# Attention stage of a hybrid decoder block: modulation sums behind the probabilities, x by token in two halves, ScalarE drains three of four panels

## The chip, the cores and the metric

One Trainium2 chip with 8 cores. Every core runs the same program on its own 64 tokens, with no exchange between them; each reads what it needs of the sequence (its window of 512 tokens) from HBM. The metric is device time in microseconds (us) of the slowest core, for one execution.

## The reference, cut to what matters

One layer on x (1, 512, 1024) and a conditioning vector c: two mixers side by side (a gated linear recurrence and attention with forget gates), merged, then a feed-forward part with a small convolution, and a last norm.

```python
mod = silu(c) @ w_ada + b_ada              # 6 x 1024 numbers: shift1, scale1, gate1, shift2, scale2, gate2
h = modulate(rmsnorm(x, g_norm1), shift1, scale1)
xr, gr, q, k, v, fl, mg = split(h @ w_in)
y_rnn = gelu(gr) * rg_lru(conv(xr))
y_attn = forgetting_attention(q, k, v, log_sigmoid(fl + b_fgate))     # 8 heads of 128
merged = g_r * (y_rnn @ w_proj_rnn) + g_a * (y_attn @ w_proj_attn)
x = x + gate1 * (merged @ w_out)
h = modulate(rmsnorm(x, g_norm2), shift2, scale2)
x = x + gate2 * ((gelu(conv(h @ w_gf)) * (h @ w_uf)) @ w_down)
out = modulate(rmsnorm(x, g_final), *split(silu(c) @ w_ada_final + b_ada_final))
```

All of it is float32.

## The kernel before, in words

The program is written engine by engine, with semaphores counted. The order of TensorE's results is one list, `panel_order` (line 109): each entry is a panel (name, number, and the engine that drains it out of its PSUM bank, A for ScalarE or D for VectorE). Panels take the 8 PSUM banks in turn, so a panel waits until the one eight places ahead of it is drained (`free_bank`, line 1299). Each draining engine goes through its panels in the order of the list; TensorE waits for a count (`wait_drained`, line 424).

Weights come in chunks of 1 MiB (128 partitions by 8 KB) in the order of `STREAM` (line 165), all issued by SyncE (line 471 and on) into a ring of slots; SyncE waits for the reader of the slot's old chunk before it issues the next. The wait holds everything behind it in its queue.

The modulation vectors past the first four groups are not made by TensorE. VectorE sums them: `ada_sum(i)` (line 907) multiplies the four 128x512 blocks of load i by the numbers of silu(c) and adds them up, one TENSOR_SCALAR or SCALAR_TENSOR_TENSOR for each block. There are 24 such sums. Their weights are loaded by GpSimd (`load_ada`, line 567), 1 MiB each, into two buffers: load i waits until sum i - 2 is done. So VectorE's place in its own row decides when a load is issued.

Attention is made for the core's own 64 tokens and 2 halo tokens. Keys are folded into the queries ("qw"), so that the scores ("s", five tiles: 0, 1, NT for the halo tokens, 2, 3) are products with h itself. For each tile VectorE adds the mask and takes the maximum (`scores_max`, line 1101), ScalarE makes the exponential (`exps`, line 778), VectorE divides by the sum (`normalise`, line 1111), TensorE turns the tile ("p_t", line 1506), and VectorE scales the result into p_t (`scale_p`, line 1125). The values are not projected by token either: TensorE first averages x by token with the probabilities ("pv", line 1515: 4 matmuls of 128x264 for each of 8 channel blocks, for each half of the heads), the drain applies norm and shift, and only then comes the product with the value weights ("o", line 1527). Panels pv 0 to 7 are the first half, then o 0, then pv 8 to 15, o 1, and the attention projection ("pa", line 1575).

x by token (`x_nat`, 2 MiB) lies where queries' weights and a copy of h lay before. SyncE may load it only when the last scores are made (panel s 3), line 505. `bcast` 0 (line 1364) turns the gate2 sums (0 to 15) into rows; it stands on TensorE between p_t and pv, and needs nothing that is late.

VectorE's row in the stage is written out at lines 1143 to 1181.

Of the kernel before, what the change touches and what calls it, by code (L numbers as in the profile page):

```python
# [33 lines left out]
T = 512  # L34
# [7 lines left out]
D = 1024  # L42
KD = D // P
# [36 lines left out]
NT = H // 2  # L80
HH2 = 2 * H
BANKS = 8
TILE_ORDER = (0, 1, NT, 2, 3)
# [25 lines left out]
def panel_order():  # L109
# [7 lines left out]
    for t in range(NR):  # L117
# [13 lines left out]
        if t in ADA_AT_TILE:  # L131
# [4 lines left out]
          ("s", 0, "D"), ("s", 1, "D"), ("s", NT, "D"), ("s", 2, "D"), ("s", 3, "D"), ("pr_halo", 0, "D"), ("pr", 0, "D")]  # L136
    o += [("p_t", t, "D") for t in range(NT + 1)]
    o += [("bcast", 0, "D")]
    o += [("pv", n, "AD"[n % 2]) for n in range(KD)]
    o += [("o", 0, "A")]  # L140
    o += [("pv", n, "AD"[n % 2]) for n in range(KD, 2 * KD)]

# [77 lines left out]
def build_program():  # L220
# [20 lines left out]
    with ctx:  # L241
        def sem(name):
            return ctx.enter_context(nc.semaphore(name))
# [140 lines left out]
        hi_done, lo_done = sem("hi_done"), sem("lo_done")  # L384
        mask_loaded, x_rows_loaded, nat_loaded = sem("mask_loaded"), sem("x_rows_loaded"), sem("nat_loaded")
        out_stored = [sem(f"out_stored{n}") for n in range(2)]
# [80 lines left out]
        def _(sp):  # L467
# [3 lines left out]
            for n, (name, c) in enumerate(STREAM):  # L471
# [30 lines left out]
                if (name, c) == ("xr", 1):  # L502
                    sp.dma_start(lru_w[:, :, :], lru_in).then_inc(lru_loaded, 16)
                    sp.dma_start(fgate[:, :, :], fgate_in).then_inc(fgate_loaded, 16)
                if (name, c) == ("pa", 2):
                    wait_panel(sp, "s", 3)
                    sp.dma_start(x_nat[:, :, :], x_nat_in).then_inc(nat_loaded, 16)
                    sp.dma_start(x_rows[:, :], x_rows_in).then_inc(x_rows_loaded, 16)
# [115 lines left out]
        def _(ae):  # L624
# [159 lines left out]
            def copy_pv(n):  # L784
                b = wait_panel(ae, "pv", n)
                half, k = divmod(n, KD)
                ae.activation(pv[half][:, k], ps[:, b, 0:HQ], ACT.Identity, scale=gs1[:, k:k + 1],
                              bias=mod[:, M_SH1 + k:M_SH1 + k + 1]).then_inc(act_drained, 1)
# [5 lines left out]
            for n, t in enumerate(TILE_ORDER):  # L794
                exps(n, t)
            for n in range(0, KD, 2):
                copy_pv(n)
            copy_o(0)
            for n in range(KD, 2 * KD, 2):
                copy_pv(n)  # L800
            copy_o(1)
# [76 lines left out]
        def _(ve):  # L878
# [270 lines left out]
            def bcast_rows(i, tile):  # L1149
                b = wait_panel(ve, "bcast", i)  # L1150
                ve.tensor_copy(tile[:, :], ps[:, b, :]).then_inc(dve_drained, 1)
# [11 lines left out]
            scores_max(2)  # L1163
            ada_sum(18)
            scores_max(3)
            normalise(3, 2)
            normalise(4, 3)
            branch_rnn()
            for t in range(NT + 1):
                scale_p(t)  # L1170
            bcast_rows(0, gate2_rows)
            ada_sum(19)
            for n in range(1, KD, 2):
                copy_pv(n)
                if n == KD - 1:
                    ada_sum(20)
            for n in range(KD + 1, 2 * KD, 2):
                copy_pv(n)
                if n < 2 * KD - 3:
                    ada_sum(21 + (n - KD) // 2)  # L1180
            ada_sum(23)


# [103 lines left out]
        def _(te):  # L1287
# [227 lines left out]
            def run_pv(n):  # L1515

                bank = free_bank("pv", n)
                half, k = divmod(n, KD)
                if k == 0:
                    wait_drained(te, "p_t", NT)  # L1520
                    te.wait_ge(nat_loaded, 16)
                for kb in range(NB):
                    ins = te.matmul(ps[:, bank, 0:HQ], x_nat[:, kb, P * k:P * k + P], p_t[:, kb, HQ * half:HQ * half + HQ],  # L1523
                                    start=kb == 0, stop=kb == NB - 1)
                ins.then_inc(panel_done, 1)
# [336 lines left out]
```

## Time and profile before

| what | us |
|---|---|
| median of 3 runs | 440.23 |
| the three runs | 437.78, 440.23, 458.51 |
| the profiled execution | 436.92 |
| its span, first to last instruction of the slowest core (core 0) | 435.2 |
| spans of the eight cores | 428.7 to 435.2 |

The span is the time in which instructions run; what lies around it, 1.7 us here, belongs to the execution. TensorE is busy in 93% of the span, but a matmul counts as busy at the half clock too.

### The profile page before, as it was taken

How to read it: one execution, taken by the hardware profiler on the slowest of the kernel's cores; microseconds unless marked ns; L12 is line 12 of the kernel's file. 1: busy time of each engine (PE TensorE's matmuls, PEld its weight loads, DVE VectorE, ACT ScalarE, POOL GpSimd, SP SyncE). 2: the span in 40 equal slices, each digit the busy share in tenths (PEclk: the TensorE clock that was granted, in tenths of full speed). 3: DMA queues.
4: the chain of work that ended last, by engine and by line, in shares of the span. 5: the costliest groups of instructions: out<-in, count | busy, mean ns of one | idle time of the engine just before them, and what ended most of it. 6: DMA issues, size and time to landing. Idle time of an engine off the chain costs nothing.

```text
span 435.2 us, 6235 instructions; the slowest of 8 cores (428.7 to 435.2 us)
## 1 busy us (share of the span) xinstructions
PE 405.7 (93%) x2044; PEld 212.5 (49%) x2044; DVE 216.8 (50%) x454; ACT 142.3 (33%) x231; POOL 23.7 (5%) x77
## 2 busy tenths in 40 slices
PE   1779999999999999999999989999999799999993
PEld 0234634444349999822654538885632422242331
DVE  0062776999899987542375573354020400028143
ACT  4141456957676892300611001010110200033220
POOL 6200000000000000000000100000000000000000
PEclk9969999999999999999899979999979699999997
DMA  7999999999645279999999999374499779999970
GB/s 206 300 316 341 327 339 345 335 342 325 232 151 194 98 218 320 338 335 341 338 340 344 344 327 320 145 283 190 154 306 331 271 248 305 340 345 344 338 303 24
DMA packets 18370, 123.41 MB, mean 284 GB/s; under 512 B 2058, under 2 KB 2570, under 8 KB 3876
## 3 DMA queue, kind: packets, MB, share of 16 engines
q1 hardware_dynamic: 14884, 97.86, 66.9%
q0 software_dynamic: 3456, 25.17, 16.9%
q8 instruction: 17, 0.28, 0.2%
q14 instruction: 13, 0.11, 0.1%
HBM read 122.76 MB, written 0.26 MB: 283 GB/s over the span
## 4 chain that ended last, share of the span: by engine, by line
PE 74%; DMA 16%; DVE 6%; issue 2%; ACT 1%; SPq 1%; DVEq 0%; ACTq 0%; POOLq 0%
PE ps L1390 17%; DMA ada_w<-w_ada 11%; PE ps L1312 11%; PE ps L1697 10%; PE ps L1523 7%; PE ps L1658 5%; DMA x_t_sb<-x_t 4%; PE ps L1400 4%; PE ps L1552 4%; PE ps L1464 3%; PE ps L1666 3%; DVE acc L923 2%; PE ps L1560 2%; PE ps L1373 2%; PE ps L1376 1%
## 5 line engine op out<-in xcount | busy, mean ns | idle before, releaser
L923 DVE SCALAR_TENSOR_TENSOR acc<-ada_w,c_pad,acc 128x512 f32<-128x512 f32 x84 | 63.0, 751 | 15.8 <-DMA ada_w<-w_ada 7.7
L1390 PE MATMUL ps<-h_t,w_ring 128*128 128x512 f32 x128 | 58.2, 608 | 0.0
L1390 PEld LDWEIGHTS ps<-h_t,w_ring 128*128 128x128 f32 x128 | 24.7, 194 | 31.1 <-issue 31.1
L1246 DVE TENSOR_SCALAR cv<-gf,vec_sb 128x64 f32<-128x64 f32 x24 | 5.9, 308 | 50.7 <-ACT gf L838 50.7
L1523 PE MATMUL ps<-p_t,x_nat_sb 128*128 128x264 f32 x128 | 30.1, 398 | 0.0
L1523 PEld LDWEIGHTS ps<-p_t,x_nat_sb 128*128 128x128 f32 x128 | 25.0, 197 | 6.0 <-issue 1.6
L571 POOL DMA_DIRECT2D ada_w<-w_ada x24 | 13.0, 542 | 257.8 <-DVE acc L923 230.9
L994 DVE SCALAR_TENSOR_TENSOR xc<-xr,vec_sb,xc 128x511 f32<-128x511 f32 (+2 forms) x30 | 22.5, 750 | 3.1
L1346 PE MATMUL ps<-w_ring,c_pad 128*32 128x512 f32 x64 | 11.0, 802 | 10.5 <-DMA w_ring<-w_ada 10.5
L1390 PE MATMUL ps<-x_t_sb,w_ring 128*128 128x512 f32 x32 | 16.8, 685 | 2.5 <-DVE x_t_sb L941 2.5
L1400 PE MATMUL ps<-xc,lru_w 128*128 128x512 f32 x40 | 19.0, 596 | 0.0
L1312 PEld LDWEIGHTS ps<-h_t,w_ring 128*128 128x128 f32 x160 | 18.1, 192 | 0.5 <-issue 0.5
L1312 PE MATMUL ps<-h_t,w_ring 128*128 128x96 f32 x160 | 18.2, 275 | 0.0
L1697 PE MATMUL ps<-w_ring,h 128*64 128x512 f32 x64 | 16.9, 650 | 0.0
L920 DVE TENSOR_SCALAR acc<-ada_w,c_pad 128x512 f32<-128x512 f32 x12 | 5.8, 481 | 22.0 <-DMA ada_w<-w_ada 22.0
L1312 PE MATMUL ps<-pv,w_ring 128*128 128x96 f32 x128 | 14.7, 276 | 0.9 <-DVE pv L1140 0.9
L1658 PE MATMUL ps<-w_ring,h_t 128*64 128x512 f32 x64 | 15.5, 605 | 0.0
L1312 PEld LDWEIGHTS ps<-pv,w_ring 128*128 128x128 f32 x128 | 14.4, 192 | 2.1 <-issue 2.1
L1140 DVE TENSOR_SCALAR pv<-ps,small,mod 128x264 f32<-128x264 f32 x8 | 4.4, 551 | 21.4 <-PE ps L1523 21.4
L1312 PEld LDWEIGHTS ps<-h_t,w_once 128*128 128x128 f32 x128 | 14.5, 192 | 0.5 <-issue 0.5
L1312 PE MATMUL ps<-h_t,w_once 128*128 128x96 f32 x128 | 14.6, 275 | 0.0
L1464 PE MATMUL ps<-q_t,w_ring 128*128 128x96 f32 x128 | 14.5, 275 | 0.0
(282 smaller groups left out, 608.3 us busy)
## 6 DMA issues: line engine op xcount, KB each, us to landing
ada_w<-w_ada POOLq DMA_DIRECT2D x24, 1024.0 KB, 11.7
w_ring<-w_ada SPq DMA_DIRECT2D x8, 1024.0 KB, 16.7
w_ring<-w_mg SPq DMA_DIRECT2D x8, 1024.0 KB, 11.2
w_ring<-w_uf SPq DMA_DIRECT2D x8, 1024.0 KB, 13.4
w_late<-w_gf SPq DMA_DIRECT2D x6, 1024.0 KB, 15.0
w_ring<-w_gf SPq DMA_DIRECT2D x6, 1024.0 KB, 16.9
w_ring<-w_down SPq DMA_DIRECT2D x6, 1024.0 KB, 26.6
w_late<-w_down SPq DMA_DIRECT2D x6, 1024.0 KB, 28.4
```

Source lines behind the costliest of these rows:

```text
L571: pool.dma_start(ada_w[i % ADA_RING][:, :, :].rearrange("p k n -> p (k n)"), ada2_in[i])\
L923: ve.scalar_tensor_tensor(a, w[:, j], c_pad[:, k, 0:1], a, ALU.mult, ALU.add).then_inc(ada_part, 1)
L994: ins = ve.scalar_tensor_tensor(y_[:, d:T], x_[:, 0:T - d], tap(d), y_[:, d:T], ALU.mult, ALU.add)
L1312: ins = te.matmul(ps[:, bank, col:col + W], weight(name, tile0 + k), rhs(k), start=k == 0, stop=k == k_tiles - 1)
L1390: ins = te.matmul(ps[:, bank, :], weight("xr", KD * t + k), rhs(k), start=k == 0, stop=k == KD - 1)
L1400: te.matmul(ps[:, bank, :], lru_w[:, 2 * t + which], xc[t % 3][:, :], start=True, stop=True)\
L1464: ins = te.matmul(ps[:, bank, Q * j:Q * j + W], weight("kt", KD * h + 4 * half + j), tiles_of(q_flat)(h), start=True, stop=True)
L1523: ins = te.matmul(ps[:, bank, 0:HQ], x_nat[:, kb, P * k:P * k + P], p_t[:, kb, HQ * half:HQ * half + HQ], start=kb == 0, stop=kb == NB - 1)
L1552: ins = te.matmul(ps[HALF * s:HALF * s + OWN, own_bank, :], tokens[:, k, HALO:Q], w[:, T * (2 * kk + s):T * (2 * kk + s) + T], start=c == ...
L1658: ins = te.matmul(ps[HALF * (r % 2):HALF * (r % 2) + OWN, own_banks[r // 2], :], gate_tokens[name](k, HALO, Q), w[:, cols:cols + T], start ...
L1666: ins = te.matmul(ps[TG * g:TG * g + TG, halo_bank, :], gate_tokens[name](k, 0, TG), w[:, T * g:T * g + T], start=c % KD == 0, stop=last)
L1697: ins = te.matmul(ps[HALF * s:HALF * s + OWN, bank, :], tokens(k), w[:, T * (2 * kk + s):T * (2 * kk + s) + T], start=k == 0, stop=k == k_ ...
```

## The change

Three edits in the attention stage.

1. VectorE's row. Sum 18 stood between the maxima of tiles 2 and 3; it now stands behind the probabilities, their scaling and the gate2 rows. Sums 20 to 23 are set anew between the drains of pv. `scale_p` goes in the order of the score tiles, and so do the panels p_t on TensorE; TensorE waits for the last of these (tile 3) and not for NT.
2. SyncE's row. x by token comes in two loads of 1 MiB, channels 0 to 511 and 512 to 1023, each with its semaphore; panel pv 0 waits for the first, pv 4 for the second. The place of these loads moves from behind chunk 2 of the attention projection to behind chunk 1.
3. ScalarE drains panels 0, 1, 2, 4, 5, 6 of each eight pv panels, VectorE 3 and 7. Before, they took turns.

```diff
@@ panel_order
-    o += [("p_t", t, "D") for t in range(NT + 1)]
+    o += [("p_t", t, "D") for t in TILE_ORDER]
     o += [("bcast", 0, "D")]
-    o += [("pv", n, "AD"[n % 2]) for n in range(KD)]
+    o += [("pv", n, "AAAD"[n % 4]) for n in range(KD)]
     o += [("o", 0, "A")]
-    o += [("pv", n, "AD"[n % 2]) for n in range(KD, 2 * KD)]
+    o += [("pv", n, "AAAD"[n % 4]) for n in range(KD, 2 * KD)]
@@ SyncE
-                if (name, c) == ("pa", 2):
+                if (name, c) == ("pa", 1):
                     wait_panel(sp, "s", 3)
-                    sp.dma_start(x_nat[:, :, :], x_nat_in).then_inc(nat_loaded, 16)
+                    for i in range(2):
+                        sp.dma_start(x_nat[:, :, T * i:T * i + T], x_nat_in[:, :, T * i:T * i + T]).then_inc(nat_loaded[i], 16)
                     sp.dma_start(x_rows[:, :], x_rows_in).then_inc(x_rows_loaded, 16)
@@ ScalarE, the same for the second half
-            for n in range(0, KD, 2):
-                copy_pv(n)
+            for n in range(KD):
+                if n % 4 < 3:
+                    copy_pv(n)
@@ VectorE
             ada_sum(17)
             scores_max(2)
-            ada_sum(18)
             scores_max(3)
             normalise(3, 2)
             normalise(4, 3)
             branch_rnn()
-            for t in range(NT + 1):
+            for t in TILE_ORDER:
                 scale_p(t)
             bcast_rows(0, gate2_rows)
+            ada_sum(18)
             ada_sum(19)
-            for n in range(1, KD, 2):
-                copy_pv(n)
-                if n == KD - 1:
-                    ada_sum(20)
-            for n in range(KD + 1, 2 * KD, 2):
-                copy_pv(n)
-                if n < 2 * KD - 3:
-                    ada_sum(21 + (n - KD) // 2)
+            copy_pv(3)
+            ada_sum(20)
+            copy_pv(7)
+            ada_sum(21)
+            ada_sum(22)
+            copy_pv(11)
             ada_sum(23)
-
+            copy_pv(15)
@@ TensorE, run_pv
                 if k == 0:
-                    wait_drained(te, "p_t", NT)
-                    te.wait_ge(nat_loaded, 16)
+                    wait_drained(te, "p_t", TILE_ORDER[-1])
+                if half == 0 and k % 4 == 0:
+                    te.wait_ge(nat_loaded[k // 4], 16)
```

VectorE before, from the probabilities to the second half of pv; `acc` rows with `ada_w` are the modulation sums, `pv` rows the drains (`pv_71` is the first half of the heads, `pv_72` the second):

```order
L1133 TENSOR_TENSOR p_t<-ps,small 128x32x2 [waits panel_done]
L1151 COPY gate_rows<-ps 128x512 [waits panel_done]
L923 SCALAR_TENSOR_TENSOR acc_128<-ada_w_130,c_pad,acc_128 128x512 [waits ada_loaded1,ada_part]
L923 SCALAR_TENSOR_TENSOR acc_128<-ada_w_130,c_pad,acc_128 128x512 [waits ada_part] x3
L1140 TENSOR_SCALAR pv_71<-ps,small,mod 128x264 [waits panel_done] x4
L920 TENSOR_SCALAR acc_126<-ada_w_129,c_pad 128x512 [waits ada_loaded0,panel_done]
L923 SCALAR_TENSOR_TENSOR acc_126<-ada_w_129,c_pad,acc_126 128x512 [waits ada_part] x3
L1140 TENSOR_SCALAR pv_72<-ps,small,mod 128x264 [waits panel_done]
```

VectorE in the changed kernel, the same stretch:

```order
L1154 COPY gate_rows<-ps 128x512 [waits panel_done]
L923 TENSOR_SCALAR acc_128<-ada_w_129,c_pad 128x512 [waits ada_loaded0,panel_done]
L926 SCALAR_TENSOR_TENSOR acc_128<-ada_w_129,c_pad,acc_128 128x512 [waits ada_part] x3
L926 SCALAR_TENSOR_TENSOR acc_128<-ada_w_130,c_pad,acc_128 128x512 [waits ada_loaded1,ada_part]
L926 SCALAR_TENSOR_TENSOR acc_128<-ada_w_130,c_pad,acc_128 128x512 [waits ada_part] x3
L1143 TENSOR_SCALAR pv_71<-ps,small,mod 128x264 [waits panel_done]
L923 TENSOR_SCALAR acc_126<-ada_w_129,c_pad 128x512 [waits ada_loaded0,panel_done]
L926 SCALAR_TENSOR_TENSOR acc_126<-ada_w_129,c_pad,acc_126 128x512 [waits ada_part] x3
L1143 TENSOR_SCALAR pv_71<-ps,small,mod 128x264 [waits panel_done]
```

Sum 18 (the first two `acc_128` rows) now stands behind the gate2 rows, and sum 20 (`acc_126`) between the drain of panel 3 and that of panel 7 where it stood behind panel 7.

SyncE before; `w_pa` are the chunks of the attention projection, `panel_done` ahead of `x_nat` is the wait for the last scores:

```order
L501 DMA w_ring_150<-w_pa 128x2048 [waits pr_chunk_done]
L501 DMA w_ring_151<-w_pa 128x2048 [waits pr_chunk_done]
L507 DMA x_nat_sb<-x_nat 128x4096 [waits panel_done]
L508 DMA x_rows<-x_rows 128x512
L501 DMA w_late_155<-w_pa 128x2048 [waits panel_done]
```

SyncE in the changed kernel:

```order
L501 DMA w_ring_150<-w_pa 128x2048 [waits pr_chunk_done]
L508 DMA x_nat_sb<-x_nat 128x4x512 [waits panel_done]
L508 DMA x_nat_sb<-x_nat 128x4x512
L509 DMA x_rows<-x_rows 128x512
L501 DMA w_ring_151<-w_pa 128x2048 [waits pr_chunk_done]
L501 DMA w_late_155<-w_pa 128x2048 [waits panel_done]
```

Chunk 2 of the projection (`w_ring_151`) went behind x by token and its wait. A half of x by token is four runs of 512 numbers (2 KB) for each partition, where the whole was one run of 4096.

## Rows read from the trace of the kernel before

**Rows 1.** Cores: span, mean granted TensorE clock (1 is full speed).

```profile
core 0: 435.2 us, clock 0.954
core 4: 434.9 us, clock 0.959
```

**Rows 2.** Chain of waits, core 0: start us, us, what ran or was waited for.

```profile
235.79 12.67 DMA ada_w<-w_ada
248.63 0.50 DVE acc L920
...
251.60 0.75 DVE prob L1106
...
255.04 1.16 PE ps L1512 x8
...
258.10 1.91 PE ps L1376 x4
260.01 15.66 PE ps L1523 x64
...
276.57 7.36 PE ps L1312 x64
```

**Rows 3.** Timeline, core 0, TensorE: start, us, engine, line; idle before and releaser.

```profile
251.18 1.09 PE L1512 MATMUL ps<-ident,prob 128*128 128x128 f32 x8
253.94 0.63 PE L1512 MATMUL ps<-ident,prob 128*128 128x128 f32 x4 [1.67 <-DVE prob L1115]
255.04 0.63 PE L1512 MATMUL ps<-ident,prob 128*128 128x128 f32 x4 [0.48 <-DVE prob L1115]
...
259.94 15.71 PE L1523 MATMUL ps<-p_t,x_nat_sb 128*128 128x264 f32 x64
276.57 7.36 PE L1312 MATMUL ps<-pv,w_ring 128*128 128x96 f32 x64 [0.91 <-DVE pv L1140]
283.76 14.43 PE L1523 MATMUL ps<-p_t,x_nat_sb 128*128 128x264 f32 x64
```

**Rows 4.** Timeline, core 4, TensorE.

```profile
250.96 2.16 PE L1512 MATMUL ps<-ident,prob 128*128 128x128 f32 x16
...
254.40 1.08 PE L1376 MATMUL ps<-acc,ones 128*64 128x512 f32 x4
259.31 15.99 PE L1523 MATMUL ps<-p_t,x_nat_sb 128*128 128x264 f32 x64 [3.83 <-DMA x_nat_sb<-x_nat]
```

**Rows 5.** Timeline, core 0, SyncE's queue.

```profile
245.73 0.33 SPq L507 DMA_DIRECT2D x_nat_sb<-x_nat  x1
```

**Rows 6.** DMA issues, core 0, 245 to 246.5 us: KB, us from issue to landing.

```profile
x_nat_sb<-x_nat SPq DMA_DIRECT2D x1, 2048.0 KB, 12.5
x_rows<-x_rows SPq DMA_DIRECT2D x1, 256.0 KB, 15.9
```

**Rows 7.** Timeline, core 0, ScalarE.

```profile
263.29 0.57 ACT L787 ACTIVATE pv<-ps,mod,small 128x264 f32<-128x264 f32 x1 [9.25 <-PE ps L1523]
```

**Rows 8.** Timeline, core 0, VectorE.

```profile
260.12 0.69 DVE L1151 COPY gate_rows<-ps 128x512 f32<-128x512 f32 x1 [1.51 <-PE ps L1376]
...
275.76 0.55 DVE L1140 TENSOR_SCALAR pv<-ps,small,mod 128x264 f32<-128x264 f32 x1 [3.01 <-PE ps L1523]
```

**Rows 9.** Timeline, core 0, GpSimd: the issue of load 20.

```profile
252.24 0.57 POOL L571 DMA_DIRECT2D ada_w<-w_ada  x1 [6.28 <-DVE acc L923]
```

**Rows 10.** DMA issues at 252, 264 and 279 us: loads 20, 21, 22.

```profile
ada_w<-w_ada POOLq DMA_DIRECT2D x1, 1024.0 KB, 11.4
...
ada_w<-w_ada POOLq DMA_DIRECT2D x1, 1024.0 KB, 11.9
...
ada_w<-w_ada POOLq DMA_DIRECT2D x1, 1024.0 KB, 7.1
```

**Rows 11.** Windows, core 0: stretch, VectorE busy, granted clock, DMA share, GB/s.

```profile
250.00:274.00 24.00, 13.03 (x23) 0.86 1.00 327
```

**Rows 12.** Windows, core 4: stretch, TensorE busy, granted clock, DMA share, GB/s.

```profile
262.00:263.00 1.00, 1.00 (x5) 0.81 1.07 328
263.00:264.00 1.00, 1.00 (x6) 1.00 1.02 254
```

More of the change, by code:

```diff
@@ L384, in build_program @@
         hi_done, lo_done = sem("hi_done"), sem("lo_done")
-        mask_loaded, x_rows_loaded, nat_loaded = sem("mask_loaded"), sem("x_rows_loaded"), sem("nat_loaded")
+        mask_loaded, x_rows_loaded, nat_loaded = sem("mask_loaded"), sem("x_rows_loaded"), [sem(f"nat_loaded{n}") for n in range(2)]
         out_stored = [sem(f"out_stored{n}") for n in range(2)]
@@ L795, in _ @@
                 exps(n, t)
-            for n in range(0, KD, 2):
-                copy_pv(n)
+            for n in range(KD):
+                if n % 4 < 3:
+                    copy_pv(n)
             copy_o(0)
-            for n in range(KD, 2 * KD, 2):
-                copy_pv(n)
+            for n in range(KD, 2 * KD):
+                if n % 4 < 3:
+                    copy_pv(n)
             copy_o(1)
@@ L1168, in _ @@
             branch_rnn()
-            for t in range(NT + 1):
+            for t in TILE_ORDER:
                 scale_p(t)
             bcast_rows(0, gate2_rows)
+            ada_sum(18)
             ada_sum(19)
-            for n in range(1, KD, 2):
-                copy_pv(n)
-                if n == KD - 1:
-                    ada_sum(20)
-            for n in range(KD + 1, 2 * KD, 2):
-                copy_pv(n)
-                if n < 2 * KD - 3:
-                    ada_sum(21 + (n - KD) // 2)
+            copy_pv(3)
[4 more added lines that the diff above has]
+            copy_pv(11)
             ada_sum(23)
+            copy_pv(15)
             b = wait_panel(ve, "pa_halo", 0)
```

## The prediction

> **What bounds the kernel now.** I read the cores first. Core 0 is the slowest and core 4 is 0.3 us behind it [rows 1], so a gain has to reach both. The question for any edit is which gap of TensorE, or which stretch at half clock, it touches. The chain of waits of core 0 [rows 2] answers it around 250 us. A load of modulation weights lands at 248.5 us, VectorE runs one modulation sum on it (first operation at 248.63), only then the score maximum of the last tile at 251.60, and TensorE gets its last two transposes at 255.04. In TensorE's own order of time [rows 3] this is two gaps, 1.67 and 0.48 us, ahead of the transposes, and then work at the lower clock: the second part of the broadcast (line 1376) takes 1.91 us in the chain [rows 2] where core 4 ran the same matmuls in 1.08 [rows 4]. The averages over the token blocks ("pv", line 1523) begin at about 260.0 us and take 15.7 us, where the second half of them takes 14.4 us [rows 3]. Then 0.91 us of waiting for the last drain, and the value product ("o", line 1312) begins at 276.57 [rows 2, 3].
>
> Core 4 shows what stands behind that wait [rows 4]. It had no gap before its transposes (16 matmuls in a row from 250.96) and ended the broadcast at 255.5 us, but then stood still for 3.83 us until x by token had landed, and began pv at 259.31. Both hurdles therefore end at nearly the same time, and the change removes both.
>
> **The change part by part.** I add times on core 0.
>
> Modulation sum 18 behind the probabilities. VectorE is free for the last maximum as soon as the panel is there. SyncE waits for that same panel to issue x by token, and did so at 245.73 [rows 5], so the panel was ready then. Maximum, exponential and scaling take 255.04 - 251.60 = 3.4 us [rows 2], so the last probabilities are ready at about 249.2, before TensorE reaches the transposes at 251.18 [rows 3]. The 1.67 and 0.48 us go. TensorE then runs like core 4: from 250.96 to 255.48 there [rows 4], so from 251.18 to 255.7 here, against 260.0 before. That is 4.3 us earlier, and with no gap ahead of it I take pv at the full clock, 14.4 us, so its last panel is done at 270.1.
>
> The order of the transposes (halo tile third instead of last) is the same work, and costs nothing.
>
> x by token in two halves. It was issued at 245.73 and took 12.5 us [rows 5, 6]. Now one chunk of the attention projection (1 MiB, "pa" 2) is issued behind it and not ahead, and pv waits only for the first MiB. Bounds: from below, half of 12.5 us less the chunk that is gone, some 4 to 6 us; from above, x_rows is the nearest row with runs of 2 KB: issued right behind x by token, some 246.1, and landed 15.9 us later at 262.0, which is 3.8 us behind the x by token that landed at 258.2, for a quarter MiB [rows 5, 6]. Four times that is 15 us. That row had a modulation load beside it all the time; the new halves have about one MiB of such loads left beside them and then none until 260. I take 7 us, so 253 for the first half and 257 for the second. pv needs them at 255.7 and 7.2 us later. Hidden, with 2.7 us to spare. The chunk that moves back is read at 312 us; hidden.
>
> For the same stretch the Trainium skill, "DMA: Bandwidth & Descriptors", section "Queues, rings and completion order", says that each DMA engine takes turns between its queues packet by packet. The x_rows row agrees: a queue with small pieces got a small share. By that rule the 2 KB pieces of the halves would lose to the load on the other queue only as long as that load lasts.
>
> ScalarE drains three of four panels. One drain takes 0.57 us on ScalarE [rows 7] and 0.55 us on VectorE [rows 8], a panel comes every 14.4 / 8 = 1.8 us, and ScalarE has nothing else there. So the engine that drains costs nothing, and the last panel of each half (numbers 7 and 15) is VectorE's before and after.
>
> Modulation sums between the drains. Here I see the price. In VectorE's new row the copy of panel 3 is followed by sum 20, and only then by the copy of panel 7, which the value product waits for. Before, sum 20 stood behind panel 7. Sum 20 needs load 20, and GpSimd issues load 20 only when sum 18 has freed the buffer: two buffers, so load n waits for sum n - 2. Sum 18 has moved:
> - broadcast done 255.7; its copy starts 0.1 later and takes 0.7 (260.12 behind 260.01 before [rows 2, 8]), so sum 18 starts at 256.4 to 256.5;
> - from the start of sum 18 to the issue of load 20 it took 252.24 - 248.63 = 3.6 us [rows 2, 9], so the issue is at 260.0;
> - landing: load 20 took 11.4 us and load 21 11.9 us, beside a busy SyncE queue [rows 10]. The DMA engines were full from 250 to 274 us [rows 11], and the same bytes have to move now, so they are full again until about then. Load 20 lands at 260.0 + 11.4 to 11.9 = 271.4 to 271.9. Bounds: 7.1 us was the duration with idle DMA ahead of it (load 22 [rows 10]), and 12.7 the longest near here [rows 2];
> - sum 20 takes 3.0 us to the next operation (248.63 to 251.60 [rows 2]) after 0.2 us of start, and from the copy of panel 7 to the value product it is 276.57 - 275.76 = 0.8 us [rows 3, 8]. So the value product starts 4.0 us after the landing, at 275.4 to 275.9, against 276.57 before.
>
> Of 4.3 + 1.3 + 0 = 5.6 us won ahead of the last panel (start of pv, and its clock), 1 us is left: TensorE waits from 270.1 to 275.6, 5.5 us, for a drain that stands behind a load. Queued behind the waiting sum on VectorE are the copy of panel 7 and sum 21; TensorE waits for the first of them and nobody for the second.
>
> The clock. After its gap of 3.83 us core 4 ran pv in 15.99 us instead of 14.43 [rows 3, 4], and the granted clock of 262 to 263 us was still 0.81 on the way up to 1.00 [rows 12]: 1.56 us lost. A gap of 5.5 us ahead of the value product should cost about the same. Bounds: nothing (the 0.91 us gap before 276.57 cost nothing), and 7.4 us if the whole product ran at half clock. I take 1.6.
>
> The Trainium skill, "TensorE: Matmul & The Clock Gate", section "What's actually happening", says that the throttled state is the default and activity releases it. It speaks against this change, since the change joins two short gaps to one long one. By the rule the half clock comes back after the new gap, which is the term above.
>
> Behind the value product nothing changes: load 22 is issued at about 276 with idle DMA and is there before sum 22, and panels 11 and 15 come when their loads have long landed (12 us after the start of the product and later).
>
> Sum on core 0: start of the value product -1.0 us (-0.7 to -1.2), clock +1.6, together +0.6 us. On core 4 the broadcast ends at 255.5 too, so its value product starts at about 275.4, against 259.31 + 15.99 + 0.9 = 276.2: -0.8 + 1.6 = +0.8. The profiled execution took 436.92 us with a span of 435.2 us; with +0.6 it is 437.5. The runs shown gave 437.78, 440.23 and 458.51. Leaving out the last, the mean of the two and of the profiled execution is 438.3 us, so I put the new time at 439.0. That is no change: a difference under 2% (8.8 us) is about what a measurement of this kernel can't tell from none.
>
> **The rivals.**
> A: load 20 is back in time. If it lands by 267 (7 us after its issue), the copy of panel 7 isn't held, the value product starts at 270.1 + 0.9 = 271.0, 5.6 us earlier, and the clock stays up: 438.3 - 5.6 = 432.7 us. For it: by 250 us the GpSimd queue is empty and SyncE's transfers run ahead alone for 10 us. Against: the bytes are the same, and at the rate of before [rows 11] they end at about 274 us. Chance 0.2.
> B, slower: the long gap costs more than in core 4. If TensorE stays at half clock for the whole value product, it takes 7.4 us more instead of 1.6: 438.3 - 1.0 + 7.4 = 444.7 us. It decides at the first matmuls behind the gap: is the clock back inside the product or behind it. For it: the gap is longer than any that the rows show here, and core 0's broadcast and pv ran slow though the gaps were under 2 us. Against: core 4 recovered within some 4 us. Chance 0.12.
> C, the change doesn't do what it says: the halves of x, in pieces of 2 KB, arrive as slowly as x_rows did, 15 us each MiB. Then pv starts at 261 instead of 255.7, panel 4 waits for the second half, and the product starts 5 us or more later than before: 444 us or more. Against: the load beside it is nearly over. Chance 0.06.
>
> **How the numbers follow.** Forecast 0.62, within 436.5 to 441.5 by itself (landing 271 to 273, clock 0 to 3 us). A 0.2, B 0.12, C 0.06. The range takes in A and most of B, 432 to 443.5 us. Faster by over 2% would need 8.8 us, more than A gives: 0.03. Slower by over 2%: only the ends of B and C, 0.04. Within 2%: 0.93.
>
> **What would show it.** Right: no gap ahead of the transposes, pv from about 255.7 at full clock, sum 20 waiting on its load until about 271.6, the copy of panel 7 right behind it, a gap of 5 to 6 us ahead of the value product and half a clock in its first microseconds. Wrong: sum 20 starting without a wait, or the value product before 272 us (A); the product longer than 10 us (B); pv waiting for x by token after 256 us (C). What would make it wrong altogether: another core or another stage deciding the end by more than the 0.3 us that part cores 0 and 4.

## The result, and the profile after

The changed kernel took 440.7 us (median of 21 runs, 439.5 to 441.89), the kernel before 440.08 us (median of 21, 436.93 to 497.32). The ratio of new to old is 1.0041, with a 95% interval of 1.0026 to 1.0055: about 1.8 us slower, and far inside the 2% that I called no change. The forecast was 439.0 us in a range of 432 to 443.5: the time is in the range, but the forecast lay a little under the median shown ahead of it, and the time went up.

In part of the executions some cores are granted a lower clock over a long stretch and take longer (7 of the 14 executions of e4 and e10 below, none of the 11 of the kernel before on the same chip), so the ratio is taken without such executions, and every "mean span" below is the mean over the cores with a mean granted clock of 0.95 or more alone.

The profiled execution took 439.85 us. Its cores (span, mean granted clock):

```profile
core 0: 431.5 us, clock 0.974
core 1: 436.3 us, clock 0.959
core 2: 436.3 us, clock 0.959
core 3: 432.6 us, clock 0.970
core 4: 429.5 us, clock 0.977
...
core 6: 438.1 us, clock 0.955
```

Core 0 was the slowest before [rows 1] and is now 3.7 us shorter; core 6 is now the slowest. Which core is the slowest changes from one execution to the next: over the 21 runs of the changed kernel each of the eight but core 4 was. TensorE's order of time on core 6, in the columns of [rows 3]:

```profile
250.84 1.09 PE L1513 MATMUL ps<-ident,prob 128*128 128x128 f32 x8
251.86 0.42 PE L1513 MATMUL ps<-ident,prob_halo 16*128 16x16 f32 x4
252.21 1.09 PE L1513 MATMUL ps<-ident,prob 128*128 128x128 f32 x8
253.23 1.07 PE L1374 MATMUL ps<-row_const,ident 10*64 10x512 f32 x4
254.24 1.08 PE L1377 MATMUL ps<-acc,ones 128*64 128x512 f32 x4
255.24 14.51 PE L1525 MATMUL ps<-p_t,x_nat_sb 128*128 128x264 f32 x64
276.66 10.10 PE L1313 MATMUL ps<-pv,w_ring 128*128 128x96 f32 x64 [6.91 <-DVE pv L1143]
```

The two gaps ahead of the transposes and the wait for x by token are gone; the broadcast runs at full clock (1.08 us, against 1.91 in [rows 2]); the first half of pv takes 14.51 us where it took 15.71 and 15.99 [rows 3, 4]. Then TensorE waits 6.91 us for a drain, and the value product takes 10.10 us where it took 7.36 [rows 3]. What it waited for stands in VectorE's row of core 6, with GpSimd's issue of load 20 and the transfer itself:

```profile
256.04 0.48 DVE L923 TENSOR_SCALAR acc<-ada_w,c_pad 128x512 f32<-128x512 f32 x1
256.62 5.88 DVE L926 SCALAR_TENSOR_TENSOR acc<-ada_w,c_pad,acc 128x512 f32<-128x512 f32 x7
262.74 0.55 DVE L1143 TENSOR_SCALAR pv<-ps,small,mod 128x264 f32<-128x264 f32 x1 [0.24 <-PE ps L1525]
272.89 0.49 DVE L923 TENSOR_SCALAR acc<-ada_w,c_pad 128x512 f32<-128x512 f32 x1 [9.59 <-DMA ada_w<-w_ada]
273.48 2.46 DVE L926 SCALAR_TENSOR_TENSOR acc<-ada_w,c_pad,acc 128x512 f32<-128x512 f32 x3
275.86 0.55 DVE L1143 TENSOR_SCALAR pv<-ps,small,mod 128x264 f32<-128x264 f32 x1
```

```profile
259.64 0.57 POOL L572 DMA_DIRECT2D ada_w<-w_ada  x1 [14.02 <-DVE acc L926]
```

```profile
ada_w<-w_ada POOLq DMA_DIRECT2D x1, 1024.0 KB, 12.7
```

Read upward: the drain of panel 7 at 275.86 stands behind sum 20; sum 20 stood 9.59 us for load 20; load 20 took 12.7 us from 259.64; and its issue waited for sum 18, which now runs from 256.04. Core 6's clock (stretch; TensorE busy; granted clock behind the POOL column):

```profile
271.00:272.00 1.00, 0.00 (x0) 0.00 (x0) 0.00 (x0) 0.00 (x0) 0.00 (x0) 1.00 0.83 287
272.00:273.00 1.00, 0.00 (x0) 0.00 (x0) 0.11 (x1) 0.00 (x0) 0.00 (x0) 0.58 0.98 369
...
277.00:278.00 1.00, 1.00 (x6) 1.00 (x6) 0.59 (x1) 0.00 (x0) 0.03 (x1) 0.50 0.97 270
...
281.00:282.00 1.00, 1.00 (x6) 1.00 (x6) 0.00 (x0) 0.00 (x0) 0.53 (x1) 0.50 0.08 33
282.00:283.00 1.00, 1.00 (x9) 1.00 (x9) 0.00 (x0) 0.00 (x0) 0.00 (x0) 0.80 0.79 90
283.00:284.00 1.00, 1.00 (x11) 1.00 (x11) 0.00 (x0) 0.00 (x0) 0.00 (x0) 1.00 0.15 57
```

The clock falls to 0.50 (1.2 GHz) in the gap and comes back at 282 to 283 us, some 5.8 us after the product began: 6 or 7 matmuls in a microsecond instead of 11.

One core of one execution misleads here, so this table takes the same rows from all eight, before and after (start of the first half of pv; start and length of the value product; start of the second half; us):

| core | pv | product | took | second half |
|---|---|---|---|---|
| 0 | 259.94, 255.24 | 276.57, 275.18 | 7.36, 9.14 | 283.76, 284.15 |
| 1 | 256.03, 252.87 | 273.62, 274.24 | 7.36, 10.66 | 280.81, 284.74 |
| 2 | 256.01, 253.19 | 273.10, 274.32 | 7.36, 10.64 | 280.29, 284.80 |
| 3 | 258.78, 255.87 | 275.34, 276.30 | 7.36, 9.10 | 282.54, 285.24 |
| 4 | 259.31, 252.44 | 276.22, 273.18 | 7.36, 9.11 | 283.41, 282.13 |
| 5 | 258.21, 252.50 | 276.53, 272.64 | 7.36, 9.38 | 283.73, 281.86 |
| 6 | 256.24, 255.24 | 273.32, 276.66 | 7.36, 10.10 | 280.51, 286.59 |
| 7 | 260.65, 250.67 | 278.26, 273.04 | 7.36, 9.71 | 285.45, 282.58 |
| mean | 258.15, 253.50 | 275.37, 274.45 | 7.36, 9.73 | 282.56, 284.01 |

In the mean pv starts 4.6 us earlier, the product 0.9 us earlier, it takes 2.4 us longer, and the second half starts 1.4 us later. The gap ahead of the product is 5.4 to 7.9 us, 6.4 in the mean. The mean of the eight spans rose by 1.4 us too (432.1 to 433.5), so in the mean nothing behind that point is won or lost.

On single cores it is. The first eight matmuls of the output projection stand some 40 us behind the start of the second half. Here they are on core 0 before and after, and on core 6 before and after:

```profile
323.89 3.60 PE L1552 MATMUL ps<-w_once,merged 128*64 128x512 f32 x8
322.71 1.94 PE L1554 MATMUL ps<-w_once,merged 128*64 128x512 f32 x8
319.07 1.94 PE L1552 MATMUL ps<-w_once,merged 128*64 128x512 f32 x8
326.64 3.68 PE L1554 MATMUL ps<-w_once,merged 128*64 128x512 f32 x8
```

Where they take more than 3 us, the granted clock was at 0.50 (core 0 before from 322 to 326 us, core 6 after from 324 to 330). That stretch came on cores 0, 3 and 4 before and on cores 1, 2, 6 and 7 after; those seven take 151.2 to 151.6 us from the start of the second half to the end of their span, the other nine 147.4 to 148.8. So core 0's second half starts 0.4 us later and its span is 3.7 us shorter, and of the 9.3 us that core 6 lost 6.1 lie ahead of that point and 3.2 behind it. What sets the stretch off on one core and not on another was not tested.

### The profile page after: what moved, and what is told of

The parts are those of the page before. It is cut to its first block, busy times and chain, and to the rows that moved or that the text cites. A ratio compares the mean times of both kernels' runs of the same rounds, so it can differ in the third digit from the quotient of the medians.

```text
span 438.1 us, 6236 instructions; the slowest of 8 cores (429.5 to 438.1 us)
## 1 busy us (share of the span) xinstructions
PE 403.7 (92%) x2044; PEld 213.7 (49%) x2044; DVE 215.3 (49%) x450; ACT 144.3 (33%) x235; POOL 23.6 (5%) x77
## 4 chain that ended last, share of the span: by engine, by line
PE 85%; DMA 7%; DVE 3%; issue 2%; SPq 1%; ACT 1%; DVEq 0%; ACTq 0%; POOLq 0%
PE ps L1391 17%; PE ps L1313 11%; PE ps L1699 10%; PE ps L1660 8%; PE ps L1554 6%; PE ps L1668 5%; DMA x_t_sb<-x_t 4%; PE ps L1401 4%; PE ps L1465 3%; PE ps L1525 3%; DMA ada_w<-w_ada 3%; PE ps L1562 3%; PE ps L1502 2%; PE ps L1503 2%; PE ps L1504 2%
## 5 line engine op out<-in xcount | busy, mean ns | idle before, releaser
L1525 PE MATMUL ps<-p_t,x_nat_sb 128*128 128x264 f32 x128 | 28.9, 387 | 0.0
L1313 PE MATMUL ps<-pv,w_ring 128*128 128x96 f32 x128 | 17.5, 306 | 6.9 <-DVE pv L1143 6.9
L1313 PEld LDWEIGHTS ps<-pv,w_ring 128*128 128x128 f32 x128 | 17.2, 222 | 8.1 <-issue 8.1
L1391 PE MATMUL ps<-x_t_sb,w_ring 128*128 128x512 f32 x32 | 15.9, 655 | 3.2 <-DVE x_t_sb L944 3.2
L788 ACT ACTIVATE pv<-ps,mod,small 128x264 f32<-128x264 f32 x12 | 6.9, 571 | 26.5 <-PE ps L1525 26.5
```

The lines of the kernel that those rows point to most:

```text
L1313: ins = te.matmul(ps[:, bank, col:col + W], weight(name, tile0 + k), rhs(k), start=k == 0, stop=k == k_tiles - 1)
L1391: ins = te.matmul(ps[:, bank, :], weight("xr", KD * t + k), rhs(k), start=k == 0, stop=k == KD - 1)
```

## The experiments

My theory: the first two edits free the start of pv and its clock; the order of VectorE's row (sum 20 ahead of the drain of panel 7) gives all of it back, because load 20 is issued late. The rival reasons were a slow x by token, ScalarE's drains, and something else of the new order. Each mean span below stands beside that of the kernel before on the same chip, 431.5 to 431.8 us in all four sets of runs (28 to 88 cores each); (n) is the number of cores. The changed kernel's own 21 runs have 435.0 (168). They come from another set of runs, so the step from 431.7 to 435.0 can hold a difference between chips; the paired ratio (+1.8 us) and the pair of profiles (+1.4 us) are the better measures of the change.

| kernel | mean span (n) | against before |
|---|---|---|
| e1_sum20_behind | 426.2 (36) | -5.5 |
| e2_two_sums_ahead | 440.2 (36) | +8.5 |
| e3_sum18_early | 424.9 (32) | -6.8 |
| e9_drains_first | 425.6 (36) | -6.1 |
| e4_bcast_fill | 425.3 (36) | -6.4 |
| e10_early_and_first | 425.9 (56) | -5.8 |
| e8_x_whole | 429.4 (34) | -2.4 |
| e5_sum18_alone | 428.8 (46) | -3.0 |
| e6_halves_alone | 425.6 (26) | -6.2 |
| e7_drains_alone | 431.7 (38) | -0.1 |
| e11_sum20_again | 425.9 (18) | -5.6 |
| e12_halves_again | 424.9 (12) | -6.6 |

**e1_sum20_behind**: the changed kernel with one line moved.

```diff
             copy_pv(3)
-            ada_sum(20)
             copy_pv(7)
+            ada_sum(20)
             ada_sum(21)
```

> The changed kernel with one edit: on VectorE sum 20 stands behind the drain of panel 7 and not ahead of it. Theory (the value product is held by a drain that stands behind the load of sum 20, and then runs at half clock): the wait of 5.4 to 7.9 us ahead of the first value product goes down to 0.9 us, the product takes 7.4 us and not 9.1 to 10.7. But sum 23 still stands ahead of the drain of panel 15, and its load landed at 289 to 294 us in the changed kernel: the second value product, which could start at about 293 us, may be held until sum 23 is done, up to 298 us, with half a clock behind the wait. So 433 to 438 us, a ratio to the kernel before of 0.985 to 0.995. Rival (the time went elsewhere: the halves of x by token, ScalarE's drains, or the clock behind 320 us): the wait shrinks and the time stays at a ratio of 1.00 to 1.005.

Core 0, TensorE:

```profile
252.89 14.51 PE L1525 MATMUL ps<-p_t,x_nat_sb 128*128 128x264 f32 x64
268.66 7.36 PE L1313 MATMUL ps<-pv,w_ring 128*128 128x96 f32 x64 [1.27 <-DVE pv L1143]
```

and VectorE, where the drain no longer waits for a load and sum 20 still does:

```profile
267.86 0.55 DVE L1143 TENSOR_SCALAR pv<-ps,small,mod 128x264 f32<-128x264 f32 x1 [6.92 <-PE ps L1525]
269.92 0.48 DVE L923 TENSOR_SCALAR acc<-ada_w,c_pad 128x512 f32<-128x512 f32 x1 [1.51 <-DMA ada_w<-w_ada]
```

The gap is 1.27 us, the product takes 7.36, and the mean span is 5.5 us below before. The line costs 8.8 us of mean span against the changed kernel (another set of runs), and 5.5 + 1.8 = 7.3 us by the paired numbers; the rows give the 5.2 us that the gap is longer (6.4 in the mean against 1.27) plus 2.4 of clock, 7.5 us. So it costs about 7 to 9 us, more than the other edits bring.

**e2_two_sums_ahead**: the opposite.

```diff
             ada_sum(20)
-            copy_pv(7)
             ada_sum(21)
+            copy_pv(7)
```

> The changed kernel with sum 21 moved ahead of the drain of panel 7 too, so that the drain waits for loads 20 and 21. Theory: load 21 landed at about 277.5 us in the changed kernel, its sum is over at 281, so the first value product starts at 281.5 to 282 us and not at 272.6 to 276.7: 5 to 8 us later, and the end moves by as much, 446 to 449 us, a ratio of 1.012 to 1.02. Rival (TensorE is not on the path there, something later decides): under 2 us more than the changed kernel.

Core 1:

```profile
254.36 14.51 PE L1525 MATMUL ps<-p_t,x_nat_sb 128*128 128x264 f32 x64
280.87 9.30 PE L1313 MATMUL ps<-pv,w_ring 128*128 128x96 f32 x64 [12.00 <-DVE pv L1143]
```

The gap doubled to 12 us, the product started where sum 21 let the drain go (280.87 us here, where I had 281.5 to 282), and the mean span went up. The price of the clock didn't grow with the gap: the product took 9.2 to 9.7 us behind gaps of 11.8 to 12.8 us on the eight cores, and 9.10 to 10.66 behind the 5.4 to 7.9 us of the changed kernel.

**e3_sum18_early**: sum 20 stays ahead of the drain, but sum 18 goes in front of the recurrent branch's products, so that load 20 is issued earlier.

```diff
+            ada_sum(18)
             branch_rnn()
...
             bcast_rows(0, gate2_rows)
-            ada_sum(18)
             ada_sum(19)
```

> The changed kernel with sum 18 moved ahead of the rest of the recurrent branch's gates (branch_rnn), into 3 us in which VectorE waits for TensorE; sum 20 stays ahead of the drain of panel 7. Theory: sum 18 runs at 248.8 to 251.9 us, load 20 is issued at 252.4 instead of 259.6 and lands by 265, so sum 20 is done before panel 7 is there and the wait of TensorE goes down to about 1 us though the order is unchanged. The scaling of the probabilities ends about 1.5 us later, so pv starts up to 1 us later. The first value product at 270.5 to 271.5 us, time 433 to 437, ratio 0.985 to 0.995. Rival (the position ahead of the drain costs by itself, whenever the load was issued): still 4 us of wait ahead of the product, ratio 1.00.

Core 0, VectorE and then TensorE:

```profile
262.65 0.49 DVE L923 TENSOR_SCALAR acc<-ada_w,c_pad 128x512 f32<-128x512 f32 x1 [1.74 <-DMA ada_w<-w_ada]
263.24 2.46 DVE L926 SCALAR_TENSOR_TENSOR acc<-ada_w,c_pad,acc 128x512 f32<-128x512 f32 x3
267.48 0.55 DVE L1143 TENSOR_SCALAR pv<-ps,small,mod 128x264 f32<-128x264 f32 x1 [1.77 <-PE ps L1525]
```

```profile
252.89 14.48 PE L1525 MATMUL ps<-p_t,x_nat_sb 128*128 128x264 f32 x64 [0.42 <-DVE p_t L1136]
268.28 7.36 PE L1313 MATMUL ps<-pv,w_ring 128*128 128x96 f32 x64 [0.92 <-DVE pv L1143]
```

Load 20 is issued at 249.47, 3.4 us ahead of the start of pv, and takes 12.7 us, no less than before; in the changed kernel it was issued at 259.64, 4.4 us behind the start of pv on cores 0 and 6. Against the start of pv the issue is some 8 us earlier; the rest of the difference is that this core is 2.4 us ahead as a whole. Sum 20 is over before panel 7 is ready, although it stands ahead of its drain as in the changed kernel. So the place in the row does no harm by itself: the harm is that the issue of its load hangs on sum 18. The price is 0.42 us of waiting for the scaled probabilities.

**e9_drains_first**: each drain ahead of the sums that it stood behind.

```diff
             copy_pv(3)
-            ada_sum(20)
             copy_pv(7)
+            ada_sum(20)
             ada_sum(21)
-            ada_sum(22)
             copy_pv(11)
-            ada_sum(23)
+            ada_sum(22)
             copy_pv(15)
+            ada_sum(23)
```

> The changed kernel with VectorE's row as drain 3, drain 7, sums 20 and 21, drain 11, sum 22, drain 15, sum 23: no load between TensorE and a drain that it waits for. Theory: both value products start 0.9 us behind their last panel, at about 270.6 and 293 us, both in 7.4 us. That is 6 us earlier than in the kernel before at the first product and 10 us at the second... less what isn't there: the second half is 22 us behind the first in any case, so 6 us in all, 432 to 434 us, ratio 0.984 to 0.989. The difference to the version that moves sum 20 alone is what sum 23 held. Rival (the gain is given back later, where the weights for the output and the feed-forward part are late): the products start as said but the time is above 436.

Core 0's gap is 1.27 us and its product takes 7.36; the mean span is 425.6, against 426.2 for e1. The sums that still stand ahead of panels 11 and 15 in e1 hardly hold anything; core 1 of e1 waited 0.44 us ahead of the second value product, and no other core did. That part of my expectation for e1 was a miss.

**e4_bcast_fill**: e9 with the gate2 broadcast between panel 7 and the value product, to fill the wait for the drain.

```diff
-    o += [("bcast", 0, "D")]
     o += [("pv", n, "AAAD"[n % 4]) for n in range(KD)]
+    o += [("bcast", 0, "D")]
...
-            bcast_rows(0, gate2_rows)
             ada_sum(18)
...
             copy_pv(7)
+            bcast_rows(0, gate2_rows)
```

> All drains ahead of the sums, and the gate2 broadcast (2 us of TensorE, nobody waits for it) moved from ahead of pv to the gap between panel 7 and the first value product. Theory: pv waits only for the scaled probabilities and x by token, so it begins up to 0.8 us earlier, and the broadcast fills the 0.9 to 1.3 us of waiting ahead of the value product: spans of undisturbed cores 1.5 to 2 us under those of the version with all drains first (mean 425.6), so 423.5 to 424.5 us. Rival (x by token isn't there yet, as on core 2 of two earlier versions, which waited 0.3 and 0.8 us): a gap ahead of pv with half a clock behind it eats the gain, mean 425 to 427.

Core 0:

```profile
254.85 14.48 PE L1525 MATMUL ps<-p_t,x_nat_sb 128*128 128x264 f32 x64 [1.21 <-DVE p_t L1136]
269.26 1.07 PE L1374 MATMUL ps<-row_const,ident 10*64 10x512 f32 x4
270.26 1.08 PE L1377 MATMUL ps<-acc,ones 128*64 128x512 f32 x4
271.27 7.38 PE L1313 MATMUL ps<-pv,w_ring 128*128 128x96 f32 x64
```

The gap ahead of the product is filled, but what the broadcast had covered comes out ahead of pv: 1.21 us for the scaled probabilities. The mean span is within 0.3 us of e9's: nothing won by the fill, and my 423.5 to 424.5 us was a miss. The ratio to the kernel before is 0.9859 (0.9808 to 0.9911), from two of its six executions (431.3 and 430.81 us); the median of all six is 442.57 us, above the 437.12 of the kernel before, so the ratio speaks for those two alone.

**e10_early_and_first**: e9 with sum 18 in e3's place.

```diff
+            ada_sum(18)
             branch_rnn()
...
-            ada_sum(18)
             ada_sum(19)
```

> All drains ahead of the sums, and sum 18 ahead of the gates of the recurrent branch (as in the version with sum 18 early). Theory: either remedy alone takes the wait ahead of the value product away, so both together add nothing to the better one: mean span of undisturbed cores 424.5 to 425.5 us (424.9 and 425.6 for the two alone). Rival (late modulation sums held something behind the attention too): 423 us or less.

The ratio is 0.9826 (0.9785 to 0.9867), the fastest version measured with an interval, from four of its eight runs, at 429.13 to 430.1 us; the interval reaches to both sides of 0.98, so a gain of over 2% isn't shown. Its mean span is no lower than that of e3, e6 or e9; what is narrower is the spread of the cores (422.6 to 428.5).

Three kernels build on the kernel before, each with one edit alone.

**e5_sum18_alone**: sum 18 behind the gate2 rows and the new order of the transposes; x by token and the drains as before, sum 20 behind the drain of panel 7.

```diff
             scores_max(2)
-            ada_sum(18)
             scores_max(3)
...
-            for t in range(NT + 1):
+            for t in TILE_ORDER:
                 scale_p(t)
             bcast_rows(0, gate2_rows)
+            ada_sum(18)
             ada_sum(19)
```

> The kernel before with one part of the change: sum 18 behind the probabilities and the gate2 rows, and the transposes and their scaling in the order of the score tiles; sum 20 stays behind the drain of panel 7, drains take turns, x by token comes whole. Theory: the two gaps ahead of the transposes go, but x by token then lands last, at 256 to 259 us, as it did on cores 2, 4 and 6 before, so TensorE has one gap of 2.5 to 4 us ahead of pv and loses up to 1.7 us of clock behind it. pv begins 0 to 1.5 us earlier than before: ratio 0.996 to 1.002. Rival (the gaps ahead of the transposes are what costs): the time falls by 4 us, ratio 0.990.

Core 1:

```profile
258.50 16.16 PE L1523 MATMUL ps<-p_t,x_nat_sb 128*128 128x264 f32 x64 [2.94 <-DMA x_nat_sb<-x_nat]
275.73 7.36 PE L1312 MATMUL ps<-pv,w_ring 128*128 128x96 f32 x64 [1.07 <-DVE pv L1140]
```

The second hurdle shows: 2.94 us for x by token and 1.65 us of clock. TensorE waited 0.3 to 4.2 us for x by token on seven of the eight cores and not at all on core 3, and pv started 2.5 us earlier than before in the mean. The edit brings 3.0 us of mean span alone. That is more than the 0 to 1.5 us that I expected, and less than the 4 us of the rival.

**e6_halves_alone**: x by token in halves, issued ahead of chunk 2 of the projection; the sums and the drains as before.

```diff
-                if (name, c) == ("pa", 2):
+                if (name, c) == ("pa", 1):
                     wait_panel(sp, "s", 3)
-                    sp.dma_start(x_nat[:, :, :], x_nat_in).then_inc(nat_loaded, 16)
+                    for i in range(2):
+                        sp.dma_start(x_nat[:, :, T * i:T * i + T], x_nat_in[:, :, T * i:T * i + T]).then_inc(nat_loaded[i], 16)
```

> The kernel before with one part of the change: x by token in two halves ahead of chunk 2 of the attention projection. Theory: x is there by 252 to 254 us, but the last probabilities still wait for sum 18. With one load less on SyncE's queue, load 18 lands at about 245 us and not 248.5 (as in the changed kernel, where it landed at 244.5 to 245.5), so the sum is over before the last scores are made, and this part alone takes away most of the wait ahead of the transposes too: pv begins at 254 to 256 us, the first value product at 270 to 272 us, ratio 0.985 to 0.992. Rival (only both parts together remove the wait, as forecast by the two hurdles): the wait ahead of the transposes stays at 1 to 2 us and the ratio is 0.996 to 1.002.

Sum 18 stands ahead of the last maximum as before. Core 0, which had the gaps ahead of the transposes [rows 3], VectorE and then TensorE:

```profile
243.84 0.49 DVE L921 TENSOR_SCALAR acc<-ada_w,c_pad 128x512 f32<-128x512 f32 x1 [0.85 <-DMA ada_w<-w_ada]
250.79 1.97 PE L1513 MATMUL ps<-ident,prob 128*128 128x128 f32 x16
```

Core 2, which had waited 3.22 us for x by token, VectorE and then TensorE:

```profile
241.54 0.48 DVE L921 TENSOR_SCALAR acc<-ada_w,c_pad 128x512 f32<-128x512 f32 x1 [1.69 <-DMA ada_w<-w_ada]
242.13 2.46 DVE L924 SCALAR_TENSOR_TENSOR acc<-ada_w,c_pad,acc 128x512 f32<-128x512 f32 x3
244.51 0.74 DVE L1107 SCALAR_TENSOR_TENSOR prob<-ps,small,mask_sb 128x512 f32<-128x512 f32 x1
```

```profile
251.78 14.48 PE L1525 MATMUL ps<-p_t,x_nat_sb 128*128 128x264 f32 x64 [0.28 <-DVE p_t L1134]
267.17 7.36 PE L1313 MATMUL ps<-pv,w_ring 128*128 128x96 f32 x64 [0.91 <-DVE pv L1141]
```

This edit alone brings 6.2 us, about as much as any version with all of them. On core 0 the 16 transposes run in one piece, and on core 2 sum 18 starts 1.8 us earlier than on the same core before (243.31, behind a wait of 3.91 us), the last maximum follows at 244.51, and pv has its data. Over the eight cores VectorE waits 0.9 to 2.4 us for load 18, where it waited 2.8 to 5.8 before, and no core has a gap ahead of the transposes, where five had one; none waits for x by token, where five did. The halves can't be what brought load 18 forward: on seven of the eight cores sum 18 has already started when x by token is issued (243.84 against 245.35 us on core 0). What is left is chunk 2 of the attention projection, which no longer stands ahead of x by token on SyncE's queue. For x by token itself the record doesn't tell the place from the halves. So one edit to SyncE's row takes away both hurdles of the kernel before.

**e7_drains_alone**: ScalarE drains three of four panels; the sums stay behind panel 7.

```diff
-    o += [("pv", n, "AD"[n % 2]) for n in range(KD)]
+    o += [("pv", n, "AAAD"[n % 4]) for n in range(KD)]
...
+            copy_pv(3)
+            copy_pv(7)
+            ada_sum(20)
+            ada_sum(21)
+            ada_sum(22)
+            copy_pv(11)
+            ada_sum(23)
+            copy_pv(15)
```

> The kernel before with one part of the change: ScalarE drains three of four pv panels, and VectorE's sums stand as drain 3, drain 7, sums 20, 21, 22, drain 11, sum 23, drain 15. Theory: a drain costs 0.57 us on either engine against a panel of 1.8 us, so no effect, ratio 0.998 to 1.002; if anything sum 22 holds drain 11, for which nobody waits. Rival (a second drain in a row on ScalarE holds a bank): gaps inside pv, ratio above 1.003.

The mean span is 431.7 us, no effect. Core 0 has the old hurdle (4.56 us for x by token, pv 17.29 us) and then a gap of 1.27 us.

**e8_x_whole**: e1 with x by token whole again and behind chunk 2.

```diff
-                if (name, c) == ("pa", 1):
+                if (name, c) == ("pa", 2):
                     wait_panel(sp, "s", 3)
-                    for i in range(2):
-                        sp.dma_start(x_nat[:, :, T * i:T * i + T], x_nat_in[:, :, T * i:T * i + T]).then_inc(nat_loaded[i], 16)
+                    sp.dma_start(x_nat[:, :, :], x_nat_in).then_inc(nat_loaded, 16)
```

> The version with sum 20 behind the drain of panel 7, with x by token whole and in its old place behind chunk 2 of the attention projection. Theory: pv waits for x by token until 256 to 259 us, 3 to 4 us later than with the halves, with up to 1.7 us of clock behind the gap: spans 3 to 5 us longer than in the version with the halves, ratio to the kernel before 0.995 to 1.002. Rival (the halves don't matter): spans as in the version with the halves, ratio 0.985 to 0.989.

Core 0:

```profile
255.84 16.17 PE L1524 MATMUL ps<-p_t,x_nat_sb 128*128 128x264 f32 x64 [2.89 <-DMA x_nat_sb<-x_nat]
273.43 7.36 PE L1312 MATMUL ps<-pv,w_ring 128*128 128x96 f32 x64 [1.42 <-DVE pv L1142]
```

429.4 us: the second edit is worth 3.2 us on e1. It can't be told from this whether the halves or the earlier place matter; no kernel had one without the other.

**e11_sum20_again** and **e12_halves_again**: e1 and e6 again, on another chip.

> The changed kernel with sum 20 behind the drain of panel 7, once more on another chip, for a ratio of whole runs. Theory: mean span of undisturbed cores 426 us again (before 431.7, the changed kernel 435.0), so the ratio to the kernel before is 0.983 to 0.990. Rival (the mean over cores fell but the slowest core, which sets the time, did not): ratio above 0.995.

> The kernel before with the halves of x by token alone, once more on another chip, for a ratio of whole runs. Theory (this part alone brings nearly all that the change could bring, since the missing chunk also brings load 18 in time): mean span of undisturbed cores 425 to 426.5 us again, ratio 0.983 to 0.990, the same as the version with sum 20 behind the drain. Rival: the first measurement, on few undisturbed cores, was too good; ratio above 0.992.

Neither gave a ratio of whole runs. The mean spans are 425.9 (18) and 424.9 (12) against 431.5 (28) for the kernel before: -5.6 and -6.6 us, as the first time. So the gain of e1 and of e6 is shown by spans of cores, and for the time of a whole run it is not shown.

## Why the prediction was right and where it was wrong

What the first two edits free: right. No gap ahead of the transposes, no wait for x by token, pv from 255.24 us on core 0 (I had 255.7) in 14.51 us at the full clock. On core 0 the first half landed 8.0 us after its issue and the second 12.0 (I had 7 and 11). They have less to spare than my 2.7 us on some cores: core 6 of e4 waited 1.91 us for the first half, and its pv took 16.16 us. And I took the two hurdles for two causes, each with its own remedy; e6 shows that one edit takes away both.

ScalarE's drains at nothing: right (e7).

The price of sum 20: the mechanism held in each link, and e1 and e3 show it from two sides. Sum 18 started at 256.04 on cores 0 and 6 (I had 256.4), load 20 was issued at 259.64 (260.0) and took 11.3 us on core 0, 12.7 on core 6 and 13.7 on core 7 (I had 11.4 to 11.9, with 12.7 as the bound). Core 0's product started at 275.18, just before my 275.4 to 275.9; core 4's at 273.18, 2.2 us before my 275.4, as its pv started 3 us before the 255.5 that I took for it. In the mean of the cores the start moved by -0.9 us, where I had -0.8 to -1.0.

The term that failed is the clock: the cost of half clock behind the gap. I took 1.6 us from a gap of 3.83 us on core 4, for a gap that I put at 5.5 us. It cost 1.78 us on core 0, 2.4 in the mean and 3.3 on cores 1 and 2. The sum of the steps is -0.9 + 2.4 = +1.5 us, where I had +0.6 to +0.8, and that is what the pair of profiles (+1.4) and the ratio (+1.8) show. The Trainium skill, "TensorE: Matmul & The Clock Gate", section "What's actually happening", says that the throttled state is the default and activity releases it; the granted clock of core 6 agrees (0.50 from within the gap until 282 us, with TensorE busy from 276.66), and by that rule the term had its right sign.

Three faults lie beside it. I took 438.3 as the base, a mean of three executions under the median shown, so that a forecast of a small loss stood as a number below that median: against the 440.23 us shown, 439.0 says faster, and the time went up. I weighed cores 0 and 4, the slowest of one execution, which had most to win; cores 1, 2 and 6 had started the product at 273.1 to 273.6 us and now start it at 274.2 to 276.7. And I wrote that nothing changes behind the value product. In the mean that held, but a core's span moved by 3 to 4 us with the stretch at half clock near 325 us, which came on three cores before and on four after. It is part of why core 6 and not core 0 decided the end, 6.6 us apart, where I had named anything over 0.3 us as a sign of being wrong altogether.

Of the rivals, A (load 20 in time) did not come: it landed at 268.4 to 272.3 us on all cores. e3 is what A would have needed, an issue some 8 us earlier. B (half clock for the whole product) went nearly half the way on cores 1 and 2, 3.3 us of 7.4; by the sign that I gave for it, a product longer than 10 us, it came on cores 1, 2 and 6 (10.66, 10.64 and 10.10 us). C did not come.

## What to carry to other kernels

When an operation is moved back, follow the buffer that it frees: the load issued on its completion moves back with it, and whoever needs that load must not stand ahead of something that the critical engine waits for. Before a wait is attacked in the engine's row, look at what the DMA engines moved just before it: here a chunk that nobody needed for another 60 us stood ahead of x by token, and one edit that moved it back, with x by token in two halves, brought as much as any version with all the edits. Price a step on all cores and not on the slowest one of one execution, as the next execution has another slowest core. And a gap that is closed in one place of the chain can open again as one longer gap in front of the next product, at a price in clock on top.

## What the runs showed of the hardware

- Behind an idle stretch of TensorE of 5.4 to 7.9 us the following 64 matmuls took 9.10 to 10.66 us instead of 7.36, and behind one of 11.8 to 12.8 us (e2) 9.2 to 9.7 us. The granted clock was 1.00 (2.4 GHz) or 0.50 (1.2 GHz) with mixed stretches of a microsecond between them; it was back 3.8 us after the work on core 0 and 5.8 us on core 6. Gaps of 0.91 to 1.42 us ahead of the value product cost nothing in any version (7.36 us).
- The length of a gap doesn't tell its price. Ahead of pv, core 3 of e6 had 0.66 us of idle time, the clock fell to 0.50 from 254 to 257 us, and pv took 1.65 us longer; core 4 of e5 had 1.68 us, the clock stayed at 1.00, and pv lost nothing:

```profile
253.71 16.15 PE L1525 MATMUL ps<-p_t,x_nat_sb 128*128 128x264 f32 x64 [0.66 <-DVE p_t L1134]
254.89 14.48 PE L1523 MATMUL ps<-p_t,x_nat_sb 128*128 128x264 f32 x64 [1.68 <-DMA x_nat_sb<-x_nat]
```

- 1 MiB on GpSimd's queue took 11.3 to 13.7 us beside a full SyncE queue (load 20 on the eight cores of the changed kernel, issued between 255.07 and 260.26 us; 12.7 in e3, issued at 249.47), and 14.2 to 15.6 us for load 21, issued 3.4 us behind load 20. The issue some 8 us earlier in e3 did not shorten load 20; against the start of pv it landed 6 to 8 us earlier.
- Holding one MiB back on SyncE's queue brought the load on the other queue forward: in e6 sum 18 started at 242.6 us in the mean of the eight cores, and at 245.8 before.
